# Two feed-forward products in a Trainium2 block: from full fp32 matmuls to three fp32r passes of high and low parts

## The chip, the cores and the metric

The kernel runs as one program on all 8 cores of one Trainium2 chip, without communication: each core computes 128 of the 1024 rows of the output. The metric is the device time of the slowest core in microseconds (us), as a median of runs. The profile is one execution, read on its slowest core, core 1.

## The reference

All data are fp32. The reference is a first block (sliding-window attention beside a diagonal state-space branch, merged, then a feed-forward part) followed by a second block. What matters here is the end of the first:

```python
D_MODEL, D_FF = 1024, 4096
        x = x + rmsnorm(merged @ w_out[l], norm_mix_post[l])
        h = rmsnorm(x, norm_mlp_pre[l])
        f = jnp.square(jax.nn.relu(h @ w_ff_in[l])) @ w_ff_out[l]
        x = x + rmsnorm(f, norm_mlp_post[l])
```

## The kernel before

**Layout.** Activations lie transposed: channels on the 128 partitions, rows along the free dimension. A core keeps N1 = 144 rows (its 128 and 16 earlier ones that the second block needs). All weights come as panels of 128 x 2048 fp32 (1 MB, 16 blocks of 128 x 128), 96 of them in a fixed order, into `raw`, a ring of SLOTS = 6 buffers. A panel's block is the stationary operand of a matmul and a 128 x 144 slice of the activations is the moving one. In the order listings one such matmul of fp32 data is one row entry; the trace has two weight loads and two matmuls for it (x64 in the trace where the program has 32). A matmul of fp32r data is one weight load and one matmul in both.

**The work in order.** Everything is written by hand, engine by engine, with semaphores; the list WORK fixes the order of the PSUM tiles on PE and each engine's code is one straight sequence. Around the change it is: `wo` (4 panels, merged @ w_out), `fi` (16 panels, h @ w_ff_in), `fo` (16 panels, hidden @ w_ff_out), then `cx` and the rest of the second block.

- `wo`: `wide` (L519 to L526) on panels of `raw`; ScalarE's `post` (L999) takes each tile out of PSUM with five instructions. Between the tiles PE adds up the squares (`sums_follow`, L547).
- VectorE's `residual` (L1275) makes the norm's factor from that sum (`root`, L1080) and then, in four steps of two instructions, `xh1`, the input of `fi` (L1283, L1284).
- `fi`: 16 tiles of 2 x 144 columns, each 16 fp32 matmuls (L525). ScalarE takes a tile out with Relu (L1026); VectorE scales it by the norm's row `RH` (L1296) and squares it into `HID` (L1297). The row is known only after tile 1, when PE has summed the squares of x1 (`n2`, L543).
- `fo`: 4 tiles, each from 4 panels of 16 fp32 matmuls over `HID` (L755), with `post` behind each.
- SyncE loads the panels in order. Panel p waits for the end of PE's work on panel p - 6, whose slot it takes (L435).
- `root` and `residual` with other names follow `fo`; `cx` starts when they are done.

A product with high and low parts is in the kernel already: `u_part` (L566) multiplies `XPH`, `XPL` (fp32r parts of x, made by L838 on ScalarE and L1110 on VectorE) with `WUH`, `WUL` in three passes, with x stationary and 512 columns of weights moving.

Of the kernel before, what the change touches and what calls it, by code (L numbers as in the profile page):

```python
# [193 lines left out]
def hybrid_kernel(nc, io, out):  # L194
# [4 lines left out]
    with ctx:  # L199
# [57 lines left out]
        R = [at(f"R{i}", [P, 2, N1], 156 + 1.125 * i) for i in range(2)]  # L257
        HID = at("HID", [P, FT, N1], 160)
        x2, xg2, xh2 = at("x2", [P, KD, N1], 64), at("xg2", [P, KD, N1], 94), at("xh2", [P, KD, N1], 99)
# [46 lines left out]
        def tiles(key, width):  # L306
# [33 lines left out]
                for n in ("win", "mix", "pre1", "mlp", "pre2", "last")}  # L340
        hid_ready = sem("hidden_ready")
        b2_in, wst_masked = sem("block2_loaded"), sem("ws_masked")
# [87 lines left out]
        def _(sp):  # L430
            def panel(p):
                if PREVIOUS[p] in (PANEL["u", 0], PANEL["u", 1]):
                    sp.wait_ge(wu_lo, KW * (PREVIOUS[p] + 1))
                elif PREVIOUS[p] is not None:
# [68 lines left out]
        def _(pe):  # L503
# [239 lines left out]
            for i in range(16):  # L743
                wide(("fi", i), PANEL["fi", i], 0, KD, N1, rows(xh1, ready=NORM["pre1"]["raw"], each=2))
                if i == 1:
                    mean_square(("n2", 0), SQ, N1, NORM["pre1"]["sq"], (4, 4))
            for i in range(4):
                begin(("fo", i))
                for j in range(2):
                    for h in range(2):  # L750
                        p = PANEL["fo", 4 * i + 2 * j + h]
                        panel_in(pe, p)
                        pe.wait_ge(hid_ready, 8 * (h + 1))
                        for k in range(BLOCKS):
                            last = mm(tiles(("fo", i), N1)[:, j, :], panel(p)[:, k, :], HID[:, BLOCKS * h + k, :],  # L755
                                      start=(h == 0 and k == 0), stop=(h == 1 and k == BLOCKS - 1))
                        part = 2 * j + h
                        end(last, ("fo_part", 4 * i + part) if part < 3 else ("fo", i))
# [53 lines left out]
        def _(act):  # L812
# [7 lines left out]

            def root(n_key, name, n):

# [197 lines left out]
            root("n1", "mix", N1)  # L1020
            pre("pre1", "mix", x1)
            for i in range(16):
                filled(act, ("fi", i))
                if i >= 2:
                    act.wait_ge(hid_ready, i - 1)
                A(R[i % 2][:], tiles(("fi", i), N1), ACT.Relu).then_inc(evicted[BANK["fi", i]], 1)  # L1026
                if i == 1:
                    root("n2", "pre1", N1)
            for i in range(4):
                post("fo", i, "mlp", "mlp_post")  # L1030
            root("n3", "mlp", N1)
# [39 lines left out]
        def _(dve):  # L1071
# [7 lines left out]

            def root(n_key, name, n, dst):  # L1080

# [192 lines left out]

            def residual(n_key, name, following, x_old, x_new, xg):  # L1275


                root(n_key, name, N1, RM)
                dve.wait_ge(NORM[name]["og"], 8)
# [11 lines left out]
            all_freed(dve, "wo", 4)  # L1291
            residual("n1", "mix", "pre1", xres, x1, xh1)
            root("n2", "pre1", N1, RH)
            for i in range(16):
                freed(dve, ("fi", i))
                link(TT(R[i % 2][:], R[i % 2][:], over_k(RH[:], 2, N1), ALU.mult))  # L1296
                TT(HID[:, 2 * i:2 * i + 2, :], R[i % 2][:], R[i % 2][:], ALU.mult).then_inc(hid_ready, 1)  # L1297
            all_freed(dve, "fo", 4)
# [88 lines left out]
        def _(pool):  # L1387
# [152 lines left out]
            pool.wait_ge(xres_in, 16)  # L1540
            gained("pre1", xres, xh1, "mlp_pre")
            pool.wait_ge(NORM["mix"]["x"], 2)
            gained("pre2", x1, xg2, "norm2")
# [120 lines left out]
```

## Time and profile before

| what | us |
|---|---|
| median of 3 runs (562.71, 563.56, 591.53) | 563.56 |
| the profiled execution, from first to last instruction, slowest core | 562.6 |
| the same, fastest core | 558.2 |
| `fi`, `n2` and `fo` on PE, from the first `fi` matmul to the last of `fo` | 237.94 to 393.67 |

In the rows, PE is TensorE's matmuls and PEld its weight loads (they overlap), DVE is VectorE, ACT ScalarE, POOL GpSimd. PEclk is the clock granted to TensorE as a share of full speed. `x64` counts instructions. The duration of one matmul holds its way through the pipelined array, so the distance between the starts of two matmuls, not the duration, says what one costs.

### The profile page before, as it was taken

The numbers are of one execution on the slowest core, as the hardware profiler recorded it, in microseconds if no ns is written. First come the engines' busy times: TensorE is split into PE (matmuls) and PEld (weight loads), VectorE is DVE, ScalarE is ACT, GpSimd is POOL, SyncE is SP. The second block draws the span as 40 slices with busy tenths as digits, with TensorE's granted clock in tenths as the row PEclk, the third lists the DMA queues.
The fourth block names the chain that finished last, engine by engine and source line by source line (L and its number), as shares of the span: only waits on it lengthen the run. The fifth ranks groups of instructions, "written<-read, shape, count | busy, mean of one in ns | idle before, by whom it ended". The sixth has DMA issues, their size and how long they took to land.

```text
span 562.6 us, 10282 instructions; the slowest of 8 cores (558.2 to 562.6 us)
## 1 busy us (share of the span) xinstructions
PE 496.3 (88%) x3706; PEld 472.7 (84%) x3706; DVE 209.5 (37%) x400; ACT 129.7 (23%) x263; POOL 133.1 (24%) x238
## 2 busy tenths in 40 slices
PE   0898999899159589599999999999699999999993
PEld 0686889788159589599999999999697999999993
DVE  3854788889854521243112100000534400000322
ACT  3653315593070132310000010110202122110001
POOL 2476876788863010010000000000000000000000
PEclk9998999899659979888888888888699999999997
DMA  7893085025307289545678766566268798888801
GB/s 218 267 319 86 0 277 174 2 76 172 128 1 155 82 251 336 204 150 169 220 219 298 248 225 220 220 224 225 79 223 300 287 308 307 298 299 296 296 5 38
DMA packets 24565, 111.13 MB, mean 198 GB/s; under 512 B 6491, under 2 KB 10436, under 8 KB 12356
## 3 DMA queue, kind: packets, MB, share of 16 engines
q1 hardware_dynamic: 21612, 109.49, 57.1%
q10 hardware_dynamic: 2904, 0.98, 0.8%
q8 instruction: 32, 0.52, 0.4%
q14 instruction: 17, 0.14, 0.1%
HBM read 108.13 MB, written 1.15 MB: 194 GB/s over the span
## 4 chain that ended last, share of the span: by engine, by line
PE 64%; POOL 19%; issue 5%; DMA 4%; DVE 3%; ACT 2%; ACTq 1%; POOLq 1%; SPq 0%; DVEq 0%
PE acc L525 45%; PE acc L755 13%; DMA raw<-in_panels 2%; DMA Lm<-Kt 2%; POOL FXr L1511 2%; POOL FXi L1514 2%; POOL M1i L1486 1%; POOL ct L1512 1%; ACTq L410 1%; POOL ct L1513 1%; PE acc L774 1%; POOL ct L1509 1%; POOL ct L1510 1%; POOL ct L1484 1%; POOL ct L1485 1%
## 5 line engine op out<-in xcount | busy, mean ns | idle before, releaser
L525 PE MATMUL acc<-xh,raw 128*128 128x128 f32 (+1 forms) x1280 | 163.6, 295 | 5.7 <-DVE xh L1284 5.7
L525 PEld LDWEIGHTS acc<-xh,raw 128*128 128x128 f32 x1280 | 163.1, 205 | 6.5 <-issue 6.5
L755 PE MATMUL acc<-HID,raw 128*128 128x144 f32 x512 | 76.1, 322 | 0.0
L755 PEld LDWEIGHTS acc<-HID,raw 128*128 128x128 f32 x512 | 75.8, 223 | 0.0
L525 PE MATMUL acc<-XN,raw 128*128 128x144 f32 x320 | 41.8, 292 | 0.0
L525 PEld LDWEIGHTS acc<-XN,raw 128*128 128x128 f32 x320 | 40.7, 194 | 0.9 <-issue 0.8
L1085 DVE RECIPROCAL RM<-MS 128x144 f32<-128x144 f32 (+1 forms) x3 | 3.1, 1019 | 99.3 <-ACT MS L824 99.3
L576 PE MATMUL acc<-WUH,XPH 128*128 128x512 f32 x64 | 20.5, 436 | 13.0 <-ACT WUH L850 12.8
L1552 POOL TENSOR_TENSOR OUT<-X,vec 128x512 f32<-128x512 f32 x2 | 2.1, 1040 | 121.0 <-DVE X L1379 121.0
L1398 POOL TENSOR_TENSOR lnr<-lnr,half_neg 128x1 f32<-128x1 f32 x1 | 0.6, 559 | 127.0 <-DVE lnr L1324 127.0
L576 PEld LDWEIGHTS acc<-WUH,XPH 128*128 128x128 f32 x64 | 12.2, 196 | 17.3 <-issue 15.4
L1296 DVE TENSOR_TENSOR R<-R,RH 128x288 f32<-128x288 f32 x16 | 7.7, 483 | 48.3 <-ACT R L1026 48.2
L1003 ACT ACTIVATE SQ<-acc 128x288 f32<-128x288 f32 x8 | 3.3, 411 | 92.3 <-PE acc L755 71.8
L525 PE MATMUL acc<-xg,raw 128*128 128x144 f32 x128 | 19.3, 321 | 4.3 <-DVE xg L1284 4.3
L525 PEld LDWEIGHTS acc<-xg,raw 128*128 128x128 f32 x128 | 19.0, 221 | 4.5 <-issue 4.5
L1026 ACT ACTIVATE R<-acc 128x288 f32<-128x288 f32 x16 | 6.6, 410 | 64.2 <-PE acc L525 64.2
L1366 DVE TENSOR_TENSOR M<-acc,G2c 128x256 f32<-128x256 f32 x4 | 1.7, 425 | 47.6 <-PE acc L525 47.6
L579 PE MATMUL acc<-WUH,XPL 128*128 128x512 f32 x64 | 18.5, 415 | 0.0
L698 PE MATMUL acc<-FXr,BBr 128*32 128x128 f32 x32 | 2.7, 420 | 17.3 <-POOL BBi L1520 17.3
L582 PE MATMUL acc<-WUL,XPH 128*128 128x512 f32 x64 | 17.6, 397 | 0.0
L1104 DVE TENSOR_REDUCE sqs<-sq 128x128 f32<-128x1024 f32 x8 | 15.8, 1980 | 1.6 <-ACT sq L832 1.5
L698 PEld LDWEIGHTS acc<-FXr,BBr 128*32 128x32 f32 x32 | 1.5, 168 | 17.5 <-issue 17.5
(317 smaller groups left out, 766.5 us busy)
## 6 DMA issues: line engine op xcount, KB each, us to landing
raw<-in_panels SPq DMA_DIRECT2D x94, 1024.0 KB, 5.5
xp<-in_x_strided SPq DMA_DIRECT2D x8, 512.0 KB, 11.1
XN<-in_x_window SPq DMA_DIRECT2D x1, 1088.0 KB, 9.6
raw<-in_panels SPq DMA_DIRECT2D x2, 512.0 KB, 10.2
b_scr<-brow ACTq DMA_DIRECT2D x1, 612.0 KB
xres<-in_x_window SPq DMA_DIRECT2D x1, 576.0 KB, 6.5
wst<-in_w_s SPq DMA_DIRECT2D x1, 512.0 KB, 9.8
out<-OUT SPq DMA_DIRECT2D x2, 256.0 KB, 2.1
```

The lines of the kernel that those rows point to most:

```text
L410: eng.dma_start(Lv[t * C:(t + 1) * C, :, g2, t * C:P], Kt[g2 * C:(g2 + 1) * C, :, 0:P - t * C]).then_inc(l_in, 16)
L525: last = mm(tiles(key, n)[:, j, :], panel(p)[:, at_ + j * kb + k, :], x(k), start=(k == 0), stop=(k == kb - 1))
L576: mm(dst, XPH[:, t % 2, KW * h + k, :], halves(h, WUH)[:, k, :], start=(h == 0 and k == 0), stop=False)
L579: mm(dst, XPL[:, t % 2, KW * h + k, :], halves(h, WUH)[:, k, :], start=False, stop=False)
L582: last = mm(dst, XPH[:, t % 2, KW * h + k, :], halves(h, WUL)[:, k, :], start=False, stop=(h == 1 and k == KW - 1))
L755: last = mm(tiles(("fo", i), N1)[:, j, :], panel(p)[:, k, :], HID[:, BLOCKS * h + k, :], start=(h == 0 and k == 0), stop=(h == 1 and k == ...
L774: last = mm(psum(("v2", 0)), xh2[:, KW * h + k, HALO:N1], panel(p, KW)[:, k, :], start=(h == 0 and k == 0), stop=(h == 1 and k == KW - 1))
L1026: A(R[i % 2][:], tiles(("fi", i), N1), ACT.Relu).then_inc(evicted[BANK["fi", i]], 1)
L1104: nc.vector.reduce_sum(sqs[:, t % 2, :], sq[:, t % 2].rearrange("p k h -> p h k"), AX.X).then_inc(x_summed, 1)
L1296: link(TT(R[i % 2][:], R[i % 2][:], over_k(RH[:], 2, N1), ALU.mult))
L1511: link(TT(FXr[:, :, n, :], c1, c2, ALU.add))
L1514: TT(FXi[:, :, n, :], c1, c2, ALU.subtract).then_inc(fx_ready, 1)
```

## The change

Both products are computed from high and low parts: `w = WH + WL`, `x = XH + XL`, and `WH*XH + WL*XH + WH*XL` in place of one fp32 product. All four are fp32r tensors. A panel is split by halves of 8 blocks into 4 buffers each of `WH` and `WL` (two panels' worth). ScalarE copies a half into `WH`; VectorE subtracts, giving `WL`; PE runs 24 matmuls for the half, each with a weight block stationary and 144 columns moving. `XH1`, `XL1` are the parts of `xh1` (ScalarE and GpSimd), `HIDH`, `HIDL` those of the hidden values: VectorE scales and clips the tile from PSUM, ScalarE squares it into `HIDH`, GpSimd squares again and subtracts. A slot of `raw` is given back by VectorE's split (`w_lo`), not by PE. The two split panels for the start of `fi` are made in the middle and at the end of `wo`.

```diff
+            def split_half(dst, p, j, xh, xl, start, stop):
+                s = half_slot(p, j)
+                pe.wait_ge(w_lo, 2 * SPLIT_NO[p] + j + 1)
+                hi, lo = (t[s][:].rearrange("p (b m) -> p b m", m=P) for t in (WH, WL))
+                for k in range(8):
+                    x = xh(k)
+                    mm(dst, hi[:, k, :], x, start=(start and k == 0), stop=False)
+                    mm(dst, lo[:, k, :], x, start=False, stop=False)
+                for k in range(8):
+                    last = mm(dst, hi[:, k, :], xl(k), start=False, stop=(stop and k == 7))
+                return last
...
             for i in range(16):
-                wide(("fi", i), PANEL["fi", i], 0, KD, N1, rows(xh1, ready=NORM["pre1"]["raw"], each=2))
+                begin(("fi", i))
+                for j in range(2):
+                    last = split_half(tiles(("fi", i), N1)[:, j, :], PANEL["fi", i], j, rows(XH1, ready=first[0], each=2),
+                                      rows(XL1, ready=first[1], each=2), True, True)
+                    if j == 0:
+                        last.then_inc(w_half, 1)
+                end(last, ("fi", i))
...
+        def half_free(eng, p, j):
+            n = SPLIT_NO[p]
+            if n >= 2:
+                if j == 0:
+                    eng.wait_ge(w_half, n - 1)
+                else:
+                    eng.wait_ge(tile_done, PANEL_END[SPLIT_PANEL[n - 2]])
...
+            def w_high(n, j):
+                p = SPLIT_PANEL[n]
+                panel_in(act, p)
+                half_free(act, p, j)
+                A(WH[half_slot(p, j)][:], raw[:, SLOT[p], j * HALF:(j + 1) * HALF], ACT.Copy).then_inc(w_hi, 1)
             for i in range(4):
                 post("wo", i, "mix", "mix_post")
+                if i < 2:
+                    w_high(i, 0)
+                    w_high(i, 1)
+            for i in range(4):
+                sl = slice(2 * i, 2 * i + 2)
+                act.wait_ge(NORM["pre1"]["raw"], i + 1)
+                A(XH1[:, sl, :], xh1[:, sl, :], ACT.Copy).then_inc(xh_hi, 1)
...
             all_freed(dve, "wo", 4)
-            residual("n1", "mix", "pre1", xres, x1, xh1)
-            root("n2", "pre1", N1, RH)
+            for n in range(2):
+                for j in range(2):
+                    w_low(n, j)
+            residual("n1", "mix", "pre1", xres, x1, xh1, MSF)
...
+            for i in range(4):
+                sl = slice(2 * i, 2 * i + 2)
+                pool.wait_ge(xh_hi, i + 1)
+                TT(XL1[:, sl, :], xh1[:, sl, :], XH1[:, sl, :].bitcast(f32), ALU.subtract).then_inc(xh_lo, 1)
+            for i in range(16):
+                freed(pool, ("fi", i))
+                TT(HS[:], R[i % 2][:], R[i % 2][:], ALU.mult).then_inc(hid_sq, 1)
+                pool.wait_ge(hid_sq, i + 1)
+                pool.wait_ge(hid_hi, i + 1)
+                TT(HIDL[:, 2 * i:2 * i + 2, :], HS[:], HIDH[:, 2 * i:2 * i + 2, :].bitcast(f32), ALU.subtract).then_inc(hid_lo, 1)
```

In the steady part of both loops ScalarE and VectorE split the panel that stands two ahead of PE's: half 0 when PE has used half 0 of the panel in the same buffers, half 1 when it has ended that panel.

TensorE, from the end of `wo` into `fi`. Before, an entry with `x_h1` data is a fp32 matmul on the panel as it was loaded:

```order
125 L525 MATMUL acc<-MG,raw 128x144 x16
126 L555 MATMUL acc<-SQ,ones 128x144 x4
127 L525 MATMUL acc<-xh_108,raw 128x144 x32
128 L543 MATMUL acc<-SQ,ones 128x144 x8
129 L525 MATMUL acc<-xh_108,raw 128x144 x224
130 L755 MATMUL acc<-HID,raw 128x144 x128
```

Now (`XH_116`, `XL_117` are the parts of `xh1`, `WH_118` and `WL_122` those of the first half panel; these are the 24 matmuls of that half, with their last rows):

```order
126 L594 MATMUL acc<-SQ,ones 128x144 x4
127 L561 MATMUL acc<-XH_116,WH_118 128x144
128 L562 MATMUL acc<-XH_116,WL_122 128x144
...
141 L561 MATMUL acc<-XH_116,WH_118 128x144
142 L562 MATMUL acc<-XH_116,WL_122 128x144
143 L564 MATMUL acc<-XL_117,WH_118 128x144 x8
144 L561 MATMUL acc<-XH_116,WH_119 128x144
```

The 8 fp32 matmuls of a half panel became 24 of fp32r, each with a stationary block of its own, and every block of `WH` is loaded twice.

VectorE between the last product of `wo`'s input (`MG`) and the input of `fi` (`xh1`). Before:

```order
223 L1273 TENSOR_TENSOR MG<-MG,GA 128x288
224 L1085 RECIPROCAL RM<-MS 128x144
225 L1086 SCALAR_TENSOR_TENSOR MS<-acc,RM 128x144
226 L1088 SCALAR_TENSOR_TENSOR MS<-MS,RM 128x144
227 L1089 SCALAR_TENSOR_TENSOR RM<-MS,RM 128x144
228 L1283 TENSOR_TENSOR Og<-Og,RM 128x288
```

Now (`WL_122` to `WL_125` are the four low half panels):

```order
223 L1347 TENSOR_TENSOR MG<-MG,GA 128x288
224 L1354 TENSOR_TENSOR WL_122<-raw,WH_118 128x1024
225 L1354 TENSOR_TENSOR WL_123<-raw,WH_119 128x1024
226 L1354 TENSOR_TENSOR WL_124<-raw,WH_120 128x1024
227 L1354 TENSOR_TENSOR WL_125<-raw,WH_121 128x1024
228 L1159 RECIPROCAL RM<-MSF 128x144
229 L1160 SCALAR_TENSOR_TENSOR MSF<-acc,RM 128x144
```

Four subtractions of 1024 elements stand ahead of the reciprocal that starts the norm.

## Rows read from the trace of the kernel before

**Rows 1.** The page: busy us of the engines, and PEclk in 40 slices.

```profile
PE 496.3 (88%) x3706; PEld 472.7 (84%) x3706; DVE 209.5 (37%) x400; ACT 129.7 (23%) x263; POOL 133.1 (24%) x238
...
PEclk9998999899659979888888888888699999999997
```

**Rows 2.** The chain that ended last, in order of time: start, us, what.

```profile
237.94 10.39 PE acc L525 x64
248.33 2.36 PE acc L543 x16
...
354.67 0.59 PE acc L555 x4
...
374.75 18.92 PE acc L755 x128
```

**Rows 3.** Stretches: us, busy of PE, PEld, DVE, ACT, POOL, PEclk, DMA share, GB/s.

```profile
21.00:46.00 25.00, 23.33 (x108) 19.11 (x107) 17.66 (x17) 13.53 (x17) 16.42 (x35) 1.00 0.82 273
...
205.00:232.00 27.00, 26.33 (x211) 25.79 (x210) 4.83 (x10) 6.07 (x20) 0.40 (x1) 1.00 0.88 314
235.00:241.50 6.50, 3.56 (x15) 3.59 (x16) 5.42 (x14) 0.00 (x0) 0.00 (x0) 0.50 0.06 26
...
316.70:393.50 76.80, 76.80 (x523) 76.80 (x522) 0.92 (x2) 4.91 (x16) 0.00 (x0) 0.81 0.62 219
444.00:515.00 71.00, 71.00 (x639) 70.83 (x636) 5.43 (x10) 11.55 (x24) 0.00 (x0) 1.00 0.86 300
```

**Rows 4.** Timeline of PE at five places: start, us of the group, instructions.

```profile
28.98 0.47 PE L562 MATMUL acc<-ones,sqs 128*128 128x2 f32 x3
...
44.27 1.07 PE L576 MATMUL acc<-WUH,XPH 128*128 128x512 f32 x4
45.18 1.07 PE L579 MATMUL acc<-WUH,XPL 128*128 128x512 f32 x4
...
115.00 0.67 PE L626 MATMUL acc<-ident,prob 72*128 72x72 f32 x8
...
420.37 7.03 PE L774 MATMUL acc<-raw,xh 128*128 128x512 f32 x16
...
444.24 71.73 PE L525 MATMUL acc<-xh,raw 128*128 128x128 f32 x640
```

**Rows 5.** Weight loads and matmuls of single lines: duration ns min/median/max.

```profile
L576 PEld LDWEIGHTS acc<-WUH,XPH x64: 186/188/334, 12.7 to 69.5; 128*128 128x128 f32 x64
...
L562 PEld LDWEIGHTS acc<-ones,sqs x16: 186/188/192, 21.0 to 49.7; 128*128 128x128 f32 x16
L562 PE MATMUL acc<-ones,sqs x16: 165/251/251, 21.2 to 49.7; 128*128 128x2 f32 x16
...
L626 PE MATMUL acc<-ident,prob x32: 223/226/284, 115.0 to 134.0; 72*128 72x72 f32 x16, 72*72 72x72 f32 x16
...
L658 PEld LDWEIGHTS acc<-ident,UT x32: 139/141/143, 93.6 to 97.0; 128*128 128x128 f32 x32
```

**Rows 6.** Groups by line and shape: busy us, mean ns of one.

```profile
L774 PE MATMUL acc<-raw,xh 128*128 128x512 f32 x16 | 7.0, 592 | 0.0
...
L838 ACT ACTIVATE XPH<-xp 128x1024 fp32r<-128x1024 f32 x8 | 8.4, 1054 | 17.7 <-PE acc L582 17.7
...
L1110 DVE TENSOR_TENSOR XPL<-xp,XPH 128x1024 fp32r<-128x1024 f32 x8 | 10.4, 1298 | 9.1 <-ACT XPH L838 8.3 <-PE acc L562 0.6 <-DVE mlp_gains L1098 0.2
...
L1539 POOL TENSOR_TENSOR xh<-xres,vec 128x576 f32<-128x576 f32 x2 | 2.2, 1146 | 28.2 <-DMA xres<-in_x_window 28.2
```

**Rows 7.** Timeline of ACT and DVE at the end of `wo`.

```profile
231.78 0.66 ACT L1009 ACTIVATE O<-acc,vec 128x144 f32<-128x144 f32 x2
...
234.24 1.05 DVE L1085 RECIPROCAL RM<-MS 128x144 f32<-128x144 f32 x1 [18.96 <-ACT MS L824]
...
237.33 0.46 DVE L1284 TENSOR_TENSOR xh<-xh,Og 128x288 f32<-128x288 f32 x1
...
240.13 0.46 DVE L1284 TENSOR_TENSOR xh<-xh,Og 128x288 f32<-128x288 f32 x1
```

More of the change, by code:

```diff
@@ L62 @@
 PREVIOUS = [max((b for b in range(p) if SLOT[b] == SLOT[p]), default=None) for p in range(NPAN)]
+SPLIT = [("fi", i) for i in range(16)] + [("fo", i) for i in range(16)]
+SPLIT_NO = {PANEL[key]: n for n, key in enumerate(SPLIT)}
+SPLIT_PANEL = [PANEL[key] for key in SPLIT]
+HALF = PAN // 2
 WORK = []
@@ L257, in hybrid_kernel @@
         R = [at(f"R{i}", [P, 2, N1], 156 + 1.125 * i) for i in range(2)]
-        HID = at("HID", [P, FT, N1], 160)
+        MSF, HS = at("MSF", [P, N1], 158.25), at("HS", [P, 2, N1], 158.8125)
+        HIDH, HIDL = at("HIDH", [P, FT, N1], 160, f32r), at("HIDL", [P, FT, N1], 178, f32r)
+        XH1, XL1 = at("XH1", [P, KD, N1], 68.5, f32r), at("XL1", [P, KD, N1], 73, f32r)
+        WH = [at(f"WH{s}", [P, HALF], 48 + 4 * s, f32r) for s in range(4)]
+        WL = [at(f"WL{s}", [P, HALF], kib, f32r) for s, kib in enumerate((144.5, 148.5, 196, 200))]
         x2, xg2, xh2 = at("x2", [P, KD, N1], 64), at("xg2", [P, KD, N1], 94), at("xh2", [P, KD, N1], 99)
@@ L433, in panel @@
                     sp.wait_ge(wu_lo, KW * (PREVIOUS[p] + 1))
+                elif PREVIOUS[p] in SPLIT_NO:
+                    sp.wait_ge(w_lo, 2 * SPLIT_NO[PREVIOUS[p]] + 2)
                 elif PREVIOUS[p] is not None:
@@ L743, in _ @@
             for i in range(16):
-                wide(("fi", i), PANEL["fi", i], 0, KD, N1, rows(xh1, ready=NORM["pre1"]["raw"], each=2))
+                first = (xh_hi, xh_lo) if i == 0 else (None, None)
+                begin(("fi", i))
[5 more added lines that the diff above has]
+                end(last, ("fi", i))
                 if i == 1:
@@ L751, in _ @@
                         p = PANEL["fo", 4 * i + 2 * j + h]
[L752 to L756, printed above, removed]
+                        pe.wait_ge(hid_hi, 8 * (h + 1))
+                        pe.wait_ge(hid_lo, 8 * (h + 1))
+                        for q in range(2):
+                            k0 = BLOCKS * h + 8 * q
+                            last = split_half(tiles(("fo", i), N1)[:, j, :], p, q, lambda k: HIDH[:, k0 + k, :], lambda k: HIDL[:, k0 + k, :],
+                                              h == 0 and q == 0, h == 1 and q == 1)
+                            if q == 0:
+                                last.then_inc(w_half, 1)
                         part = 2 * j + h
@@ L819, in after, with root @@
                 act.wait_ge(achain, chain[0])
-            def root(n_key, name, n):
+            def root(n_key, name, n, MS=MS):
                 filled(act, (n_key, 0))
@@ L1273, in _, with w_low, residual @@
                 TT(MG[:, sl, :], MG[:, sl, :], GA[:, sl, :], ALU.add).then_inc(m_ready, 1)
-            def residual(n_key, name, following, x_old, x_new, xg):
-                root(n_key, name, N1, RM)
+            def w_low(n, j):
+                p = SPLIT_PANEL[n]
+                dve.wait_ge(w_hi, 2 * n + j + 1)
+                s = half_slot(p, j)
+                TT(WL[s][:], raw[:, SLOT[p], j * HALF:(j + 1) * HALF], WH[s][:].bitcast(f32), ALU.subtract).then_inc(w_lo, 1)
+            def residual(n_key, name, following, x_old, x_new, xg, MS=MS):
+                root(n_key, name, N1, RM, MS)
                 dve.wait_ge(NORM[name]["og"], 8)
@@ L1291, in _, with hidden_scaled @@
             all_freed(dve, "wo", 4)
-            residual("n1", "mix", "pre1", xres, x1, xh1)
-            root("n2", "pre1", N1, RH)
-            for i in range(16):
-                freed(dve, ("fi", i))
-                link(TT(R[i % 2][:], R[i % 2][:], over_k(RH[:], 2, N1), ALU.mult))
-                TT(HID[:, 2 * i:2 * i + 2, :], R[i % 2][:], R[i % 2][:], ALU.mult).then_inc(hid_ready, 1)
+            for n in range(2):
+                for j in range(2):
+                    w_low(n, j)
+            residual("n1", "mix", "pre1", xres, x1, xh1, MSF)
+            def hidden_scaled(i):
+                filled(dve, ("fi", i))
+                if i >= 2:
+                    dve.wait_ge(hid_hi, i - 1)
+                    dve.wait_ge(hid_sq, i - 1)
+                STT(R[i % 2][:], tiles(("fi", i), N1), 0.0, over_k(RH[:], 2, N1), ALU.max, ALU.mult
+                    ).then_inc(evicted[BANK["fi", i]], 1)
+            for i in range(16):
+                if i == 1:
+                    w_low(3, 0)
+                    w_low(3, 1)
+                    root("n2", "pre1", N1, RH, MSF)
+                    hidden_scaled(0)
+                    hidden_scaled(1)
+                    continue
+                w_low(i + 2, 0)
+                if i >= 2:
+                    hidden_scaled(i)
+                w_low(i + 2, 1)
+            for i in range(14):
+                w_low(i + 18, 0)
+                w_low(i + 18, 1)
             all_freed(dve, "fo", 4)
```

37 lines of the change are left out of this document (27 added, 10 removed).

## The prediction

> **What bounds the kernel now.** I read the page's busy times and slices first [rows 1]: TensorE is busy for 88% of the span, and PEclk drops to a run of 8s in the middle. Then the chain of waits in order of time [rows 2]: from 237.94 to 393.67 us it consists of nothing but matmuls, those of `fi` (L525), of the small sum `n2` (L543) and of `fo` (L755). So no wait, no transfer and no other engine decides there; what one matmul costs decides. Then the stretches [rows 3]: in `fo` VectorE and ScalarE are nearly idle (0.92 and 4.91 us of 76.8), DMA is at 0.62 of its time, and the granted clock is 0.81, although 1.00 was granted in `wo` (205 to 232) and in the second block (444 to 515).
>
> The price of a product before: `fo` has 512 trace matmuls for 256 of the program, and 128 of them take 18.92 us [rows 2], 0.148 us each, so 0.296 us for a fp32 product. There are 256 in `fi` and 256 in `fo`. The break-even is plain from this: three fp32r matmuls win only if one costs less than 0.296 / 3 = 0.099 us, and somewhat less, since the change also costs time at its edges.
>
> **What a fp32r matmul with 144 columns costs.** The trace has no such instruction, only the one with 512 columns. Four of these lie 45.18 - 44.27 = 0.91 us after the four before [rows 4]: 0.227 us each at clock 1.0. The fp32 matmul streams its columns more than once; this one streams 512 in 0.227 us, so 144 would need 0.064 us by proportion. That would be a clear win, but a second thing must fit into the same time: a stationary block of 128 columns must be loaded for each.
>
> How long a load takes stands where nothing else is to be done. The sums at L562 have 128 stationary columns and only 2 moving ones: three take 0.47 us, one alone 0.251 [rows 4, 5], so they follow each other by (0.47 - 0.251) / 2 = 0.11 us at full clock. Moving two columns cannot be the reason; the load is. Is a fp32r load cheaper? The load of `XPH` in the 512-column product has a median duration of 188 ns, as that of the fp32 block of L562 [rows 5]. A kind of load that is cheaper would show: the transposes' (L658) has 141 ns. So I take a fp32r load as dear as a fp32 one, 0.11 us.
>
> The fp32 form loads twice per product and streams in the meantime: at 128 moving columns 640 take 71.73 us [rows 4], 0.112 each. Now each of the three passes loads: 3 x 0.11 = 0.33 us against 0.296, although the array streams for half of it only. The change takes away streaming, which was the bound, and puts weight loads in its place, which come 1.5 times as often and are worth more than what was taken away.
>
> The value and both ends: below, 0.110 us (the load alone). Above, 0.122: a fp32 instruction of 512 columns (L774) streams twice as many in (7.03 - 0.592) / 15 = 0.429 us [rows 4, 6], half of which is 0.215, so the fp32r form at 0.227 has 0.012 us of its own that may come on top of the load (that load and streaming lie wholly one behind the other is excluded: 0.227 is less than 0.215 + 0.11). I take 0.114, nearer to the load. The lower end for an unseen form, if its load were like the transposes', is a rival below.
>
> **The clock.** Before, the stage has 0.81. What does the new stage get? In 444 to 515 loads are back to back (0.112 us each) with 128 columns streamed twice under each, and the clock is 1.00 throughout; from 21 to 46 us, where fp32r matmuls of 512 columns follow each other at 0.227 us, it is 1.00 too [rows 3, 4]. The new stage loads as the former does and streams less than either. I take 1.00. If it were 0.81 the price is 0.114 / 0.8125 = 0.140 us; that is a rival.
>
> The Trainium skill (TensorE: Matmul & The Clock Gate, the note on the peak-current limiter in the section "Seeing it yourself") says that dense matmuls on three or more cores of a die bring its clock to 13/16, and to budget for that. The stage before agrees (0.81), the stretch from 444 to 515, as dense, doesn't (1.00); by the rule the sum would be the rival's.
>
> **The edges.** (a) Start of `fi`. Four `w_low` stand on VectorE ahead of the norm's reciprocal, behind the wait for the last eviction of `wo`, which ended at 231.78 + 0.66 = 232.44 [rows 7]. One takes 1.22 to 1.3 us (L1110, [rows 6]): 4 x 1.22 = 4.9, so the reciprocal starts at 237.3, not 234.24: +3.1 us. (VectorE sat idle for 18.96 us before [rows 7], in which they could have been hidden, but the wait for all of `wo` comes first.) All behind it on VectorE moves with it, and TensorE waits for that. (b) Then `XH1` is a copy on ScalarE, 0.4 us more. The first matmul is at 237.94 + 3.5 = 241.4. (c) The first 16 matmuls are paced by the four pairs of VectorE (237.33 to 240.13, 0.93 us each [rows 7]) as they were before; they are through at 244.9. GpSimd's `XL1` of 288 elements takes some 0.6 us (half of 1.146 for 576 [rows 6]) and is done before. (d) Before, TensorE sat idle from the end of `wo` to 237.94 and its clock was at 0.50, the lower level of 1.2 GHz, from 235 to 241.5 [rows 3], 3.5 us into `fi`. The idle time is now 3.5 us longer; I let the lower level last for some 4 us after 244.9: 2 us.
>
> **The sum, on the profiled execution.** 32 panels x 48 = 1536 matmuls, less 16: 1520 x 0.114 = 173.3 us. 244.9 + 173.3 + 2.0 (clock) + 2.0 (`n2`, 2.36 at the lower clock) + 1.0 (two sums within `fo`, 0.59 each before) = 423.2 us for the last matmul of `fo`, against 374.75 + 18.92 = 393.67 [rows 2]: +29.5. From there on the sequence is the same instructions and the same waits as before; the panels of the second block are in their slots earlier rather than later, which was no wait. The span becomes 562.6 + 29.5 = 592.1. The median of the runs shown lies 1.0 above the span, so 593 us.
>
> **What is hidden.** A panel takes TensorE 48 x 0.114 = 5.5 us. ScalarE needs 2 x 1.05 us and a square of 288 elements, which VectorE does in 0.46 [rows 7], 2.6 us for it, VectorE 2 x 1.3 + 0.46 = 3.1, GpSimd two operations of 0.6 [rows 6, 7]: each has half of its time free. A panel's transfer is 1.05 MB in 5.5 us, 191 GB/s; 314 were reached in 205 to 232 [rows 3]. Half 1 of panel i + 2 can be split when panel i has ended; behind it stand on both engines the eviction of tile i (0.46 us each) and the other half, so it is ready some 3.2 us later, while TensorE needs it 5.5 + 2.7 = 8.2 us later. At i = 1 the root of `n2` (about 2.5 us) comes between; the slack takes that too. The evictions of `wo` 0 and 1 get 2.1 us of copies behind them on ScalarE, which was idle for about that between tiles; what is late is caught up by `wo` 3. If this cover failed, every panel would show a wait for `w_lo` on TensorE.
>
> **Rivals.**
> B, the lower clock stays (slower): it was granted 0.81 from the eighth us of `fi` on, and the same 8 cores work at the same time. 1520 x 0.140 = 212.8 in place of 173.3: 593 + 39.5 = 632 us. Against it stands 444 to 515 at 1.00.
> C, the load is cheaper than I take it, and the change is faster. The transposes of 72 moving columns, four of eight with 128 stationary ones, follow each other by (0.67 - 0.226) / 7 = 0.063 us [rows 4, 5]: a block of 128 columns can be loaded in that. If fp32r blocks went so, the pass would be limited by streaming (0.064), and the panel (48 x 0.064 = 3.1 us) by VectorE (3.1) and the transfers (1.05 MB at 314 GB/s, 3.3 us). With 0.070 us: 1520 x 0.070 = 106.4, 66.9 less than mine: 526 us. It decides from a price under 0.095 us. Against it: the durations, 188 and not 141 ns. The Trainium skill (the same page, "Back-to-back issue gap") gives about 81 ns for each load and matmul of 128 columns in a steady stream. The 0.112 of rows 4 contradicts it for fp32 data; by the rule the sum would be 173.3 - 123.1 = 50.2 us less, 543 us, and I give that figure a third of the chance of C.
> D, at 144 columns the fp32r form streams as often as fp32 does (0.24 us per product at clock 1.0, as 0.296 x 0.81): 1520 x (0.244 - 0.114) = +198, 790 us. Only 512 columns are shown; nothing speaks for it else.
> E, a price of 0.092 to 0.101: within 2%, as when loads overlap more than L562 shows.
>
> **How the numbers follow.** Mine 0.71, B 0.12, C 0.10, D 0.03, E 0.04. The own range of mine: 0.110 gives 587, 0.122 gives 605, with 4 us on either side for the edges: 583 to 609. The range goes up to B with its edge and leaves out C, D, E: 580 to 635. A measurement tells about 2%, 11 us: faster 0.10, same 0.04, slower 0.86.
>
> **What would show it.** In the new profile: L561, L562, L564 with starts 0.11 to 0.12 us apart, their loads near 188 ns and PEld busy all the time; PEclk near 1.0 from 250 to 420 us; PE idle for some 9 us ahead of `fi` with VectorE's four `WL` in it; no waits for `WL` later. I am wrong if the starts are under 0.1 us apart, if PEclk is 0.81, or if TensorE waits for ScalarE or VectorE within a panel.

## The result and the profile after

| | before | after |
|---|---|---|
| median of the runs shown, us | 563.38 | 598.09 |
| lowest of them | 562.71 | 596.96 |
| ratio, with its 95% interval | | 1.0627 [1.0594, 1.0659] |
| span of the profiled execution | 562.6 | 597.5 |
| last matmul of `fo` ends (profile) | 393.67 | 429.0 |
| from there to the span's end | 168.9 | 168.5 |

The change makes the kernel 6.3% slower, 34.7 us in the median; 593 us was predicted. In some executions the cores of one die show a lower clock and take longer: ratios and intervals leave these out, and where a chip gave too few others (the second and the fourth below) the medians given are those of all its runs.

The profile of after is read on its slowest core, core 5. The page, with the lines that answer to [rows 1]; in the last one, the columns are the busy us and the mean ns of one, then the idle time before them and what ended it:

```profile
PE 529.4 (89%) x4218; PEld 505.5 (85%) x4218; DVE 282.8 (47%) x448; ACT 197.0 (33%) x331; POOL 165.8 (28%) x274
...
PEclk9897999899598698559999999999979999999997
...
L561 PE MATMUL acc<-XH,WH 128*128 128x144 f32 x256 | 64.9, 293 | 10.0 <-ACT XH L1082 10.0
```

TensorE is as busy as before (89% against 88%), only longer. The row of 8s in PEclk is gone, and a pair of 5s stands at slices 17 and 18 (239 to 269 us). What paces `fi` is in the last row: in 256 products TensorE waited for another engine 10.0 us, all of it at the start. The same in stretches, as [rows 3]: us, busy of PE, PEld, DVE, ACT and POOL, granted clock, DMA share, GB/s:

```profile
247.10:264.10 17.00, 17.00 (x81) 17.00 (x81) 6.03 (x6) 4.43 (x5) 0.31 (x1) 0.50 0.18 63
264.20:267.10 2.90, 2.90 (x16) 2.90 (x16) 1.22 (x1) 1.06 (x1) 0.00 (x0) 0.62 0.00 0
267.20:342.00 74.80, 74.80 (x672) 74.80 (x672) 43.02 (x46) 33.90 (x43) 23.81 (x30) 1.00 0.59 202
343.00:429.00 86.00, 86.00 (x772) 86.00 (x771) 36.24 (x30) 35.19 (x45) 7.55 (x5) 1.00 0.53 194
```

From 267.2 us on, PE and PEld have no gap: 672 matmuls in 74.80 us at clock 1.00, 0.111 us each. In the first row 81 matmuls took 17.00 us, at clock 0.50. The timeline of TensorE around both (start, us of the group, instructions):

```profile
242.35 0.46 PE L561 MATMUL acc<-XH,WH 128*128 128x144 f32 x1 [9.16 <-ACT XH L1082]
...
247.06 1.91 PE L564 MATMUL acc<-XL,WH 128*128 128x144 f32 x8
248.77 0.41 PE L561 MATMUL acc<-XH,WH 128*128 128x144 f32 x1
...
264.13 3.29 PE L582 MATMUL acc<-SQ,ones 128*128 128x144 f32 x16
267.17 0.32 PE L561 MATMUL acc<-XH,WH 128*128 128x144 f32 x1
...
300.94 0.27 PE L561 MATMUL acc<-XH,WH 128*128 128x144 f32 x1
301.05 0.28 PE L562 MATMUL acc<-XH,WL 128*128 128x144 f32 x1
301.16 1.06 PE L564 MATMUL acc<-XL,WH 128*128 128x144 f32 x8
302.06 0.27 PE L561 MATMUL acc<-XH,WH 128*128 128x144 f32 x1
```

Read the starts, not the durations, which overlap. Late in `fi` eight matmuls take 302.06 - 301.16 = 0.90 us; over the 1440 after 267.17 the mean is 0.1116. At half clock eight take 248.77 - 247.06 = 1.71 us, 0.213 each. The clock came back with the 16 fp32 matmuls of `n2` at L582, not before.

And VectorE beside GpSimd at the start of `fi`, which [rows 7] showed alone:

```profile
233.58 4.63 DVE L1354 TENSOR_TENSOR WL<-raw,WH 128x1024 fp32r<-128x1024 f32 x4 [17.34 <-ACT O L1058]
238.13 1.04 DVE L1159 RECIPROCAL RM<-MSF 128x144 f32<-128x144 f32 x1
...
242.52 1.06 DVE L1364 TENSOR_TENSOR Og<-Og,RM 128x288 f32<-128x288 f32 x1
243.69 0.87 DVE L1365 TENSOR_TENSOR xh<-xh,Og 128x288 f32<-128x288 f32 x1
```

```profile
242.35 1.88 POOL L1647 TENSOR_TENSOR XL<-xh,XH 128x288 fp32r<-128x288 f32 x2 [35.87 <-ACT XH L1082]
```

The four `WL` stand ahead of the reciprocal, as predicted. While GpSimd makes `XL`, VectorE's two operations take 1.06 and 0.87 us in place of 0.45 and 0.46. The Trainium skill (SBUF — State Buffer, "SBUF: two separate sides") says that a VectorE operation with two inputs in SBUF and a GpSimd operation that reads SBUF lock each other out of a port pair that they share; the trace agrees, with 0.61 and 0.41 us lost.

### The profile page after: what moved, and what is told of

The parts are those of the page before. It is cut to its first block, busy times and chain, and to the rows that moved or that the text cites. A ratio compares the mean times of both kernels' runs of the same rounds, so it can differ in the third digit from the quotient of the medians.

```text
span 597.5 us, 11652 instructions; the slowest of 8 cores (594.3 to 597.5 us)
## 1 busy us (share of the span) xinstructions
PE 529.4 (89%) x4218; PEld 505.5 (85%) x4218; DVE 282.8 (47%) x448; ACT 197.0 (33%) x331; POOL 165.8 (28%) x274
## 4 chain that ended last, share of the span: by engine, by line
PE 64%; POOL 18%; issue 6%; DVE 5%; ACT 3%; DMA 2%; POOLq 1%; DVEq 0%; SPq 0%; ACTq 0%
PE acc L551 28%; PE acc L564 10%; PE acc L562 10%; PE acc L561 10%; DMA raw<-in_panels 2%; POOL ct L1614 1%; POOL FXi L1616 1%; POOL M1i L1588 1%; POOL FXr L1613 1%; POOL ct L1615 1%; POOL ct L1611 1%; PE acc L823 1%; POOL ct L1612 1%; POOL ct L1586 1%; ACT FXg L1014 1%
## 5 line engine op out<-in xcount | busy, mean ns | idle before, releaser
L1354 DVE TENSOR_TENSOR WL<-raw,WH 128x1024 fp32r<-128x1024 f32 x64 | 80.4, 1263 | 97.4 <-ACT WH L1072 80.1
L551 PEld LDWEIGHTS acc<-xh,raw 128*128 128x128 f32 x768 | 86.7, 192 | 0.7 <-issue 0.7
L551 PE MATMUL acc<-xh,raw 128*128 128x128 f32 (+1 forms) x768 | 86.9, 276 | 0.0
L1072 ACT ACTIVATE WH<-raw 128x1024 fp32r<-128x1024 f32 x64 | 67.1, 1055 | 58.6 <-PE acc L564 58.6
L561 PE MATMUL acc<-XH,WH 128*128 128x144 f32 x256 | 64.9, 293 | 10.0 <-ACT XH L1082 10.0
L562 PE MATMUL acc<-XH,WL 128*128 128x144 f32 x256 | 64.8, 293 | 0.0
L561 PEld LDWEIGHTS acc<-XH,WH 128*128 128x128 f32 x256 | 53.5, 209 | 10.4 <-issue 10.4
L562 PE MATMUL acc<-HIDH,WL 128*128 128x144 f32 x256 | 58.9, 276 | 0.0
L561 PE MATMUL acc<-HIDH,WH 128*128 128x144 f32 x256 | 58.8, 275 | 0.0
L562 PEld LDWEIGHTS acc<-XH,WL 128*128 128x128 f32 x256 | 53.7, 210 | 0.0
```

Source lines behind the costliest of these rows:

```text
L561: mm(dst, hi[:, k, :], x, start=(start and k == 0), stop=False)
L562: mm(dst, lo[:, k, :], x, start=False, stop=False)
L1072: A(WH[half_slot(p, j)][:], raw[:, SLOT[p], j * HALF:(j + 1) * HALF], ACT.Copy).then_inc(w_hi, 1)
L1354: TT(WL[s][:], raw[:, SLOT[p], j * HALF:(j + 1) * HALF], WH[s][:].bitcast(f32), ALU.subtract).then_inc(w_lo, 1)
```

## The experiments

The theory: **in this stage a fp32r matmul costs what loading its 128 stationary columns costs**, 0.11 us at full clock, however little it streams. The rivals were that streaming, or a cost per instruction, sets the distance. The second question was the half clock at the start. Runs of one chip are compared with each other. The experiments ran on four chips, called the second to the fifth here; the profiles of before and after name none and count as the first. The medians of the kernel before differ between them.

### One size at a time

`e4_moving64` streams 64 of the 144 columns and leaves the others out; `e5_stationary64` loads 64 of the 128 stationary columns and leaves out the other half of the output channels:

```diff
# e4; the other two matmuls alike
...
-    mm(dst, lo[:, k, :], x, start=False, stop=False)
+    mm(dst[:, 0:64], lo[:, k, :], x[:, 0:64], start=False, stop=False)
...
# e5; the other two matmuls alike
...
-    mm(dst, lo[:, k, :], x, start=False, stop=False)
+    mm(dst[0:64], lo[:, k, 0:64], x, start=False, stop=False)
...
```

> Every one of the 1536 fp32r matmuls of the two feed-forward products streams 64 of its 144 columns; stationary blocks, splits and waits stay, so 80 of 144 columns of each output are left out. My theory (the load of the 128 stationary columns sets the distance of 0.112 us): starts stay 0.11 to 0.112 us apart, time within 5 us of 598, unless the clock falls with less streaming (then up to 200 us more, PEclk 0.5). Rival (streaming counts beside the load, or a cost per column): the distance falls towards 0.06 to 0.08 us and the time by 45 to 75 us.

> Every one of the 1536 fp32r matmuls loads 64 of the 128 stationary columns and streams all 144; half of each output's channels is left out. My theory: a load of 64 columns needs about 0.06 us, so streaming (0.06 us) decides, starts 0.06 to 0.07 us apart where nothing else waits; a panel would need 3.1 us, so waits for VectorE's and ScalarE's splits (3.1 us per panel) appear; time 520 to 540 us. Rival (a fixed cost per fp32r instruction of 0.11 us): distance and time unchanged, 593 to 603 us.

`e4`: median 772.40 us, where before has 574.74 on that chip. Two stretches, and the timeline:

```profile
242.00:400.00 158.00, 157.09 (x735) 156.97 (x734) 50.95 (x55) 38.35 (x49) 24.85 (x32) 0.50 0.30 105
400.00:575.00 175.00, 175.00 (x821) 175.00 (x820) 39.30 (x33) 37.60 (x48) 6.98 (x7) 0.50 0.27 97
```

```profile
449.63 1.89 PE L564 MATMUL acc<-HIDL,WH 128*128 128x64 f32 x8
451.34 0.40 PE L561 MATMUL acc<-HIDH,WH 128*128 128x64 f32 x1
451.55 0.40 PE L562 MATMUL acc<-HIDH,WL 128*128 128x64 f32 x1
```

Less than half the streaming, and the distance is no shorter: 0.213 us, as after has at clock 0.50 with 144 columns. The same at full clock is seen on core 0 of this run, which had 1.00 for some 7 us after `n2`: 24 matmuls in 270.22 - 267.54 = 2.68 us, 0.112 each, as after with 144 columns. So streaming doesn't set it.

```profile
267.54 1.06 PE L564 MATMUL acc<-XL,WH 128*128 128x64 f32 x8
270.22 1.06 PE L564 MATMUL acc<-XL,WH 128*128 128x64 f32 x8
```

The two stages took 334.4 us on the slowest core, against 186.5 in after, because the clock stayed at its lower level (1.2 GHz) through all of both rows. The expectation had this as its exception.

`e5`: median 567.44 us, below the 574.74 of before on that chip.

```profile
330.07 0.23 PE L561 MATMUL acc<-HIDH,WH 128*64 128x144 f32 x1
330.14 0.23 PE L562 MATMUL acc<-HIDH,WL 128*64 128x144 f32 x1
```

The starts are 0.067 us apart, near the 0.064 that the prediction had for streaming 144 columns. Nothing but the number of stationary columns was changed, and with the same instructions at the same places the distance fell from 0.112 to 0.067: it was the load. In these two stages together `e5` takes 55.6 us less than after. The total is above what was expected, because the chip is slower elsewhere: `e3`, below, has 618.85 us on it, some 4.5 more without its edit, and 623.4 - 55.6 = 567.8. TensorE now also waits for `WL` in places, 14.7 us in 15 waits: the splitting engines, hidden in after, come out as soon as the load doesn't cover them.

The Trainium skill (TensorE: Matmul & The Clock Gate, "LDWEIGHTS (loading the stationary operand)") gives the time of a load in ns as the number of columns divided by 1.2: 0.107 us for 128. The 0.1116 of after agrees within 5% at clock 1.00; at clock 0.50 the rows show 0.213, twice the 0.107.

### The half clock

`e2_warm` gives TensorE 18 extra fp32 products before `fi`, `e3_mid` 8 after the first half panel; both go to a tile that later products overwrite.

```diff
# e2, ahead of fi's first panel
+    if i == 0:
+        for w in range(18):
+            mm(tiles(("fi", i), N1)[:, 0, :], ones[:], MG[:, w % KD, :], start=True, stop=True)
# e3, behind its first half
+    if i == 0:
+        for w in range(KD):
+            mm(tiles(("fi", i), N1)[:, 1, :], ones[:], MG[:, w, :], start=True, stop=True)
```

> 18 fp32 matmuls (ones times the merged data, their result overwritten) are put ahead of the first split matmul, in the 9 us in which TensorE waited. Theory of the clock (fi starts at half clock because TensorE idles, and the fp32r matmuls, bound by loads, do not bring it back, while the fp32 sum n2 did): TensorE's clock is 1.00 through most of fi 0 and 1, starts there 0.112 instead of 0.213 us apart, 8 to 10 us less: 588 to 590. Rival (the clock comes back by itself at a fixed time after a stretch, n2 by chance): still half until about 266 us, 598.

> 8 fp32 matmuls like those of n2 are put behind the first half panel of fi, at about 249 us. By the theory that full fp32 streaming lifts the clock and fp32r matmuls bound by loads do not: PEclk 1.0 from about 252 instead of 266 us, 5 us less net of the 2 to 3.5 us that the 8 cost. By the rival (fixed time): half clock until 266, 600 to 602 us.

`e2` failed its expectation (626.81 us, before on that chip 574.74, and after some 623 by the estimate above). Stretches and the first matmul of `fi`:

```profile
236.00:241.00 5.00, 1.52 (x13) 1.30 (x11) 4.45 (x7) 0.00 (x0) 0.00 (x0) 1.00 0.76 280
241.50:242.20 0.70, 0.00 (x0) 0.00 (x0) 0.60 (x3) 0.44 (x1) 0.00 (x0) 0.53 1.10 421
242.00:268.00 26.00, 24.89 (x113) 24.74 (x114) 11.89 (x13) 6.93 (x10) 4.02 (x4) 0.50 0.19 71
```

```profile
242.26 0.46 PE L561 MATMUL acc<-XH,WH 128*128 128x144 f32 x1 [4.75 <-ACT XH L1085]
```

The extra products kept the clock at 1.00 up to 241 us, then it fell all the same and stayed down until `n2`. TensorE still sat idle for 4.75 us behind them, and the clock was down (0.53 from 241.5 to 242.2) before the first fp32r matmul began at 242.26: it fell in the idle time. That the fp32r stream with 144 columns doesn't pull it down from 1.00 is seen in after, where it held 1.00 for the 1440 matmuls. `e3` took the other side, lifting it:

```profile
248.37 4.10 PE L792 MATMUL acc<-MG,ones 128*128 128x144 f32 x16
252.13 0.41 PE L561 MATMUL acc<-XH,WH 128*128 128x144 f32 x1
252.38 0.27 PE L562 MATMUL acc<-XH,WL 128*128 128x144 f32 x1
252.49 0.28 PE L561 MATMUL acc<-XH,WH 128*128 128x144 f32 x1
```

```profile
253.00:268.00 15.00, 15.00 (x135) 15.00 (x134) 6.50 (x10) 5.31 (x7) 1.48 (x2) 1.00 0.37 138
```

With 16 matmul records of fp32 the distance goes from 0.213 to 0.11 and the clock to 1.00, some 14 us sooner than after had it. First matmul of `fi` to first of `fo`: 95.4 us against 99.9 in after, 4.5 gained with the 3.8 us of the extra products paid. So after some microseconds at 0.50 the fp32r stream, bound by loads, did not lift the clock here, and fp32 matmuls did. They don't always: in `e4` the same 16 of `n2` left the clock of the slowest core at 0.50, and on core 0 they lifted it, but it fell again from 272 us on, with TensorE busy without a gap:

```profile
267.00:271.00 4.00, 4.00 (x39) 4.00 (x38) 2.37 (x6) 1.37 (x3) 1.11 (x2) 1.00 0.52 215
275.00:280.00 5.00, 5.00 (x25) 5.00 (x25) 2.42 (x2) 1.06 (x1) 1.64 (x2) 0.50 0.55 193
```

So with 64 moving columns the stream itself brought the clock down.

### The splits ahead of the norm

`e1_early_low` moves the four first `w_low` ahead of the wait for the last eviction of `wo`; `e11_early_mid` has that and the edit of `e3`.

```diff
-    all_freed(dve, "wo", 4)
     for n in range(2):
         for j in range(2):
             w_low(n, j)
+    all_freed(dve, "wo", 4)
```

> The four subtractions that make the low parts of the first two panels stand ahead of VectorE's wait for the last eviction of wo instead of behind it, nothing else. My theory of the edge: VectorE did them in an idle stretch of 17 us, the reciprocal starts 3 to 4 us earlier, and so does fi: 594 to 595. Rival (the first matmuls run at half clock anyway and the clock comes back only with n2, so an earlier start moves all of it alike): the same number; or (the clock's return is tied to another time) no change, 598.

> Both edits of the edges: the early subtractions (fi starts 3 to 4 us earlier) and 8 fp32 matmuls behind the first half panel (clock at 1.00 some 12 us earlier, 6 us less, 2 to 3 spent). Against the changed kernel on the same chip 6 to 9 us less. If the edges were worth nothing: within 2 us of it.

In `e1` the reciprocal starts at 233.41 (238.13 in after) and the first matmul of `fi` at 237.64 (242.35):

```profile
237.64 0.46 PE L561 MATMUL acc<-XH,WH 128*128 128x144 f32 x1 [6.24 <-ACT XH L1082]
```

Of these 4.7 us, 1.8 are not the edit's: in `e1` the sums that end `wo` on TensorE already begin 1.8 sooner (230.67 against 232.47). TensorE's idle time ahead of `fi` fell from 9.16 to 6.24 us, 2.9 less, against the 3.1 of the prediction's term (a): it was on the path. From the first matmul of `fi` to the last of `fo` both take the same (186.9 and 186.5 us). Its total, 613.76 us (ratio to before on its chip 1.0886 [1.0861, 1.0911]), can't be set against 598.09, since after was not run there. That is why after itself was run once more (next part) beside `e11`: 610.36 against 617.67 us, 7.3 us less by both edits. In the profiled executions the medians of the two dies are 8.4 and 9.7 us less.

### Both kernels on another chip

`e9_before_again` is the kernel before and `e10_after_again` is after, both unchanged.

> The kernel before, unchanged, profiled on the same chip as the next three. In the runs of two other chips the granted clock was 0.81 for long stretches of the second block, which it was not in the first profiles of either kernel. Theory A (this is the chip's, whatever the kernel): such stretches here too, outside fi and fo, at the same share as in the next run. Theory B (a kernel that runs fi and fo at the full clock is brought down later instead): the second block here at 1.00, after 0.81 all through fi and fo.

> The changed kernel, unchanged, on the same chip as the others. fi and fo take 186 to 187 us again by either theory. Theory A: the second block has the same clock as the kernel before has on this chip; ratio near 1.06. Theory B: it has 0.81 in more than half of the second block and the kernel before does not; ratio near 1.09.

Medians 564.54 (566.62 for the runs of before around them) and 617.67. Here the change costs 51 us, not 35; in the profiled executions it is 56.7 by the median of the first die's cores and 53.1 by the other's. `e9` in `fi`, `fo` and the second block, then `e10` in `fo` and the second block:

```profile
238.00:316.00 78.00, 77.18 (x551) 77.21 (x552) 22.38 (x48) 8.21 (x19) 3.36 (x3) 0.86 0.67 223
316.00:393.00 77.00, 72.55 (x578) 72.18 (x577) 8.23 (x16) 7.63 (x23) 0.00 (x0) 0.98 0.69 240
410.00:555.00 145.00, 143.18 (x1132) 141.48 (x1130) 22.48 (x51) 19.49 (x37) 2.64 (x3) 0.88 0.63 224
```

```profile
342.00:429.00 87.00, 87.00 (x780) 87.00 (x780) 36.94 (x31) 35.18 (x45) 7.55 (x5) 1.00 0.55 194
445.00:605.00 160.00, 160.00 (x1222) 154.71 (x1221) 31.43 (x77) 18.43 (x36) 1.60 (x2) 0.88 0.66 228
```

In the fp32 form the two stages depend on the chip: 155.4 us on the first one, at clock 0.81, 138.0 here. In the fp32r form they take 186.5 and 186.9. At clock 0.98 one fp32 product of `fo` costs some 0.245 us here (63.7 us from its first matmul to its last, less about 1 for the two sums, over 256), against 3 x 0.1116 = 0.335. The kernel before was profiled on these two chips alone, and the first, on which the prediction was made, has the lower clock in just these stages; even so the fp32r form lost there. The second block has 0.88 in both kernels here, so that clock goes with the chip and not with the change (theory A of the expectations), though the ratio came out near the 1.09 of theory B, because the fp32 form gained in `fi` and `fo`.

### A form with two loads per product

If loads are the price, the cure is fewer loads. `e6_wide` keeps high and low part of the input side by side, so that a block of `WH` is loaded once and meets both as one operand of 288 columns:

```diff
...
-    mm(dst, hi[:, k, :], x, start=(start and k == 0), stop=False)
-    mm(dst, lo[:, k, :], x, start=False, stop=False)
-for k in range(8):
-    last = mm(dst, hi[:, k, :], xl(k), start=False, stop=(stop and k == 7))
+    mm(o.rearrange("p (c n) -> p c n", c=2), hi[:, k, :], x, start=(start and k == 0), stop=(stop and k == 7))
+    last = mm(o[:, 0:N1], lo[:, k, :], x[:, 0, :], start=False, stop=(stop and k == 7), skip_group_check=True)
...
```

The two sums lie in one bank; ScalarE copies the second one out, and VectorE adds it to the first. `e8_wide_early_warm` adds the edits of `e1` and `e2`; `e12_wide_order` is `e6` with the edit of `e1` and with ScalarE's half 1 of panel i + 2 split after the copy of tile i, but ahead of the wait for its scaled form; `e13_wide_grouped` is `e12` with the 8 narrow products first and then the 8 wide ones.

> WH is loaded once per block: one matmul streams XH and XL (288 columns) past it, one streams XH past WL; the two sums lie in 288 columns of a bank each, ScalarE copies the second out and VectorE adds it. Two loads per product instead of three. If loads and streaming are each the bound of their own matmul: 0.122 + 0.112 = 0.234 us per product at full clock (0.335 in the changed kernel, 0.296 before), 512 x 0.101 = 52 us less than the changed kernel: about 546 us. Rival 1 (VectorE, some 3.7 us per panel, and the transfers at 280 GB/s become the bound): 550 to 570, with waits for WL. Rival 2 (more streaming brings the granted clock down to 0.81): 0.288 per product, 570 to 580.

> The kernel with one wide and one narrow matmul per block, with the early subtractions and the 18 fp32 matmuls ahead of fi. If both edges add up: 3 us and, as the wide matmuls stream more and may bring the clock back by themselves, 0 to 8 us less than the wide one alone: 536 to 543 us. If the wide kernel is bound by VectorE's splits: less than 4 us gained.

> The wide kernel with the early subtractions, and ScalarE splits half 1 of the panel two ahead before it waits for VectorE's scaled tile, not after. Theory (fi was bound by the round ScalarE - VectorE - ScalarE of 4.97 us per panel, a latency and not a throughput): panel time in fi 3.9 to 4.1 us, set by TensorE, waits for WL under 3 us in all, fi 12 to 16 us shorter than in the wide kernel's run (84 us from the first matmul of fi to the first of fo). Rival (throughput of VectorE): 4.6 us or more per panel.

> As e12_wide_order, but a half panel's 8 narrow matmuls (XH past WL) come first and its 8 wide ones after them. In e12 a pair takes 0.245 us, not 0.234, and TensorE waited 8.0 us for GpSimd's XL at the start of fi. Theory (each matmul costs the larger of its load, 0.112, and its streaming, 0.122 for 288 columns; alternating adds 0.01 per pair): 0.234 us per product and a half panel 1.87 us, 5 us less in fi and fo; and the start of fi waits for XH alone, 1 to 3 us less. Some 6 to 8 us below e12, that is 560 to 563 beside a kernel before at 564 to 566: at best 1% faster than both kernels, and the same within 2%. Rival (the pair's 0.245 is the sum of what the two cost in any order): 568, no change in the distance.

| | chip | median, us | before there | ratio | `fi`, us | `fo`, us |
|---|---|---|---|---|---|---|
| after | first | 598.09 | 563.38 | 1.0627 [1.0594, 1.0659] | 99.9 | 86.6 |
| `e6_wide` | third | 584.17 | 563.94 | 1.0363 [1.0342, 1.0385] | 84.2 | 68.1 |
| `e8_wide_early_warm` | third | 581.03 | 563.94 | 1.0309 [1.0285, 1.0333] | 83.9 | 68.1 |
| `e12_wide_order` | fourth | 568.37 | 566.62 | medians only | 70.8 | 67.8 |
| `e13_wide_grouped` | fifth | 550.04 | 538.31 | 1.0227 [1.0197, 1.0257] | 71.5 | 69.5 |

(`fi` is from its first matmul to the first of `fo`, `fo` from its first to its last.) The totals of `e6` and `e8` are above what was expected in part for the chip's sake (`e1`, on the same one, has 613.76 us, some 2.9 more without its edit; 616.7 less the 34.2 us that `e6` saves in both stages is 582.5), and in part because 34.2 us were saved and not 52. In `fo` it is 86.6 to 68.1 us, 18.5 of the 26 that the theory had for it: TensorE waits for the low part of the hidden values at the start, and the clock falls for some 3 us behind that (0.72 on the mean of 334 to 340 us):

```profile
334.05 0.37 PE L567 MATMUL acc<-HIDB,WH 128*128 128x288 f32 x1 [1.83 <-POOL HIDB L1683]
```

In `fi` it gives less still, and the timeline of `e6` says why. These are the first matmuls of two panels one after the other:

```profile
285.31 0.37 PE L567 MATMUL acc<-XB,WH 128*128 128x288 f32 x1 [0.85 <-DVE WL L1375]
...
290.28 0.37 PE L567 MATMUL acc<-XB,WH 128*128 128x288 f32 x1 [0.86 <-DVE WL L1375]
```

A panel takes 4.97 us, its 16 products only 3.9, and TensorE waits for `WL` each time: a round through ScalarE and VectorE has become the bound. In `e8` the wide form starts sooner (240.12 against 242.83 us) and `fi` stays at 83.9, so the total falls by only 3.1 us. `e12` changes the order of ScalarE's work alone in this stage (its other edit lies ahead of `fi`), and the round is gone: `fi` 70.8 us, 13.4 less. Then the price of a pair remains:

```profile
339.55 0.34 PE L567 MATMUL acc<-HIDB,WH 128*128 128x288 f32 x1
...
339.79 0.34 PE L567 MATMUL acc<-HIDB,WH 128*128 128x288 f32 x1
```

0.24 to 0.25 us from the start of one pair, a wide and a narrow matmul, to the next. Is that because a load hides badly beside a short stream? `e13` groups them:

```profile
330.08 1.28 PE L568 MATMUL acc<-HIDB,WH 128*128 128x288 f32 x8
331.19 1.01 PE L566 MATMUL acc<-HIDB,WL 128*128 128x144 f32 x8
332.04 1.27 PE L568 MATMUL acc<-HIDB,WH 128*128 128x288 f32 x8
```

Eight wide ones take 1.11 us (0.139 each), eight narrow ones 0.85 (0.106), together 1.96 or 0.245 per product, in any order. The narrow ones are bound by the load, the wide ones stream. And 0.245 is just what the fp32 form costs at full clock. The kernel before shows it in `wo`, at clock 1.00 [rows 3], where 16 products take 226.28 - 222.36 = 3.92 us:

```profile
222.36 4.08 PE L525 MATMUL acc<-MG,raw 128*128 128x144 f32 x32
226.28 0.65 PE L555 MATMUL acc<-SQ,ones 128*128 128x144 f32 x4
```

So at full clock the wide form can equal before and has nothing to gain on it: `e12` stands 0.3% above it in the medians (0.7% above those of `e9`), with 138.6 us for the two stages against 138.0 in `e9`, and `e13` stays 2.3% behind. No version that computes the whole product beat the kernel before on its chip. What no run shows is the wide form on the first chip: there the fp32 form takes 155.4 us at clock 0.81, and by estimate the 138.6 us of `e12` would be 17 less, if the clock stayed at 1.00.

## Why the prediction was right, and where it was off

**The price of a matmul** was right in kind and near in size: 0.114 predicted, 0.1116 measured at clock 1.00, and `e4` and `e5` show that it is the load, not the stream. The reading behind it was that of the sums with 2 moving columns [rows 4, 5]. Over 1440 matmuls the difference gave back 3.5 us.

**The clock in the steady part** was 1.00 as taken, so rival B did not come. The Trainium skill's note on the peak-current limiter (TensorE: Matmul & The Clock Gate, "Seeing it yourself") would have had 0.81: the rows after show 1.00 in `fi` (from 267 us) and `fo` on the first chip and in `fo` on the fourth (`e10`), while the second block, with its fp32 matmuls, has 0.88 on the fourth.

**Rival C** (loads as cheap as the transposes') is excluded by the 0.1116. The Trainium skill (TensorE: Matmul & The Clock Gate, "Back-to-back issue gap") has about 81 ns for a load and a matmul of 128 columns; the same 0.1116 contradicts it for fp32r data. Rival D, four streams, is excluded by `e5`, whose 0.067 leaves room for one.

**What is hidden** held: no wait for `WL` within the panels of after. That the cover was thin is seen in `e5` and `e6`, where a panel took TensorE less and waits came.

**Where it was off** is term (d) of the edges, the clock at the start of `fi`. The working, on the profiled execution:

| term | predicted | measured | difference, us |
|---|---|---|---|
| (a), (b): first matmul of `fi` | 241.4 | 242.35 | +1.0 |
| (c): the 16 paced ones are through | 3.5 later | 4.7 later | +1.2 |
| (d): next 80 matmuls, with the lower clock | 9.1 + 2.0 | 17.1 | +6.0 |
| `n2` | 2.0 | 3.0 | +1.0 |
| 1440 matmuls | 164.2 | 160.7 | -3.5 |
| two sums within `fo` | 1.0 | 1.1 | +0.1 |
| last matmul of `fo` | 423.2 | 429.0 | +5.8 |

The prediction let the lower level end some 4 us after the paced products, because before it had ended 3.5 us into `fi` [rows 3]. But what ran then was fp32. The clock stayed at 0.50 until the fp32 matmuls of `n2` came at 264.13, and `e3` shows that fp32 matmuls put in sooner bring it back sooner. The first matmul of `fi` came 1.0 late by no step of the change: on the slowest core of this profile the first matmul of `wo` already stood 1.0 later (214.95 against 213.98). Term (c) missed that VectorE would be slowed by GpSimd's `XL` beside it: its two operations lost 0.61 and 0.41 us, most of the 1.2; and `XL` itself takes 0.94 us, not 0.6. The range held because 0.122 us as the upper price left room for it; the terms of the edges alone did not (4 us allowed; (c), (d) and `n2` needed 8.2). That the total came within 5 us owes something to luck: the price, too high, took back 3.5 of the 9.3 us that the edges had too low.

What stays open: why the fp32 matmuls of `n2` lifted the clock in after and not on the slowest core of `e4`, and why the chips differ in where they grant 0.81. The fifth chip's 538.31 us for the kernel before was not profiled. By an estimate from rows of other chips it fits a full clock in the two stages: 512 x 0.245 = 125 us and some 4 for sums and start, 26 less than the 155.4 of the first chip, whose second block had 1.00 already; 563.4 - 26 = 537. Its runs have a mean granted clock near 0.95, against 0.90 on the first chip, which fits. That is argued, not shown.

## What to carry to other kernels

Before a full fp32 product is broken into cheaper passes, count stationary loads, not only streamed columns: a matmul cost about the larger of the two in these runs, and here 128 columns of load (0.11 us) outweigh 144 columns of stream (0.064), so three passes lost to a form that streams more and loads twice. Where passes share a stationary block, put their moving operands side by side (3 loads became 2, and `fo` went from 86.6 to 68.1 us); then look at the engines that feed the stage, since their order of work is the next bound (13.4 us by moving one copy). And look at the clock at each start after a wait: the same wait is dearer ahead of matmuls that don't bring it back.

## What the runs showed of the hardware that was not expected

- A stream of fp32r matmuls bound by loads, with PE and PEld busy without a gap, left the granted clock at 0.50 for 17 us in after, and for 333 us in `e4` with 64 moving columns. It ended with 16 matmul records of fp32 in after (3.3 us, `n2`) and in `e3` (4.1 us), but not on the slowest core of `e4`, where `n2` ran too. In `e5`, with 64 stationary and 144 moving columns, it came back without fp32 matmuls (1.00 from 248 us, `n2` at 251.77). In `e6`, with 288 columns in every second matmul, it came back by itself too, at 252.9 us, before `n2` (256.10). Its two stretches on either side:

```profile
244.00:252.90 8.90, 8.04 (x34) 7.64 (x35) 5.88 (x7) 4.25 (x6) 2.14 (x2) 0.50 0.01 2
252.90:262.00 9.10, 9.10 (x76) 9.06 (x74) 6.12 (x9) 3.10 (x6) 0.00 (x0) 1.00 0.49 155
```

- The time of a load goes with the granted clock: 0.1116 us at 1.00, 0.213 at 0.50. With 64 stationary columns the matmul cost 0.067.
- A fp32r matmul that streams costs more than its columns at 2.4 GHz: 288 columns 0.139 us for 0.120, 512 columns 0.227 for 0.213.
- With the same 144-column stream the clock held 1.00 for 160 us in after; with 64 columns it fell from 1.00 to 0.50 without any idle time (core 0 of `e4`).
- One program, five chips: 538 to 575 us for the kernel before, with 0.81 granted in different stages. A change that costs 35 us on one costs 51 on another, so gains in a stage at 0.81 should be tried on more than one.
